# Weights in row slabs, and SiLU over two PSUM banks, in a hybrid attention and SSD layer

## The edit

The SSD weights come as 40 row slabs, 128 rows of up to 1,024 contiguous columns each, instead of 37 column slabs (128 columns of `w_in`, or 64 of `w_out`, over all rows). The casts alternate between VectorE and ScalarE. In the gate projection both halves of a block (`n` = 0 and 1) are multiplied into two neighbouring banks, and one SiLU over 1,024 columns follows.

```diff
+          def load_w2(src2, dst2, bdst, wd):
+              s = wcnt[0] % 2
+              wcnt[0] += 1
+              stv = wst[s][:, 0:wd]
+              S.dma(ldw[s], stv, src2, writes=[bwst[s]])
+              if s == 0:
+                  S.op(DVE, lambda h: h.tensor_copy(out=dst2, in_=stv), reads=[bwst[s]], writes=[bdst])
+              else:
+                  S.op(ACT, lambda h: h.activation(out=dst2, in_=stv, func=AF.Copy), reads=[bwst[s]], writes=[bdst])
...
-                  for c in range(20):
-                      c0 = 4096 + c * 128
-                      load_w(win_d[:, c0:c0 + 128].rearrange("(k p) c -> p k c", p=128), wssd[:, :, c * 128:(c + 1) * 128],
-                             bwssd, (8, 128))
-                  load_w(win_d[:, 6656:6672].rearrange("(k p) c -> p k c", p=128), wssd[:, :, 2560:2576], bwssd, (8, 16))
-                  for c in range(16):
-                      load_w(wout_d[:, c * 64:(c + 1) * 64].rearrange("(k p) c -> p k c", p=128), wout[:, :, c * 64:(c + 1) * 64],
-                             bwout, (16, 64))
+                  for k in range(8):
+                      for (c0, wd) in ((0, 1024), (1024, 1024), (2048, 528)):
+                          load_w2(win_d[k * 128:(k + 1) * 128, 4096 + c0:4096 + c0 + wd], wssd[:, k, c0:c0 + wd], bwssd, wd)
+                  for k in range(16):
+                      load_w2(wout_d[k * 128:(k + 1) * 128, :], wout[:, k, :], bwout, 1024)
...
                       for bb in range(4):
+                          pzz = bank2(2)
                           for n in range(2):
-                              pi = 2 + ((bb * 2 + n) % 2)
-                              pz = bank(pi)
                               for k in range(8):
-                                  S.op(PE, lambda h, k=k: h.matmul(pz, lhsT=HT[:, k, bb * 128:(bb + 1) * 128],
+                                  S.op(PE, lambda h, k=k: h.matmul(bank(2 + n), lhsT=HT[:, k, bb * 128:(bb + 1) * 128],
                                                                    rhs=wssd[:, k, n * 512:(n + 1) * 512], start=(k == 0), stop=(k == 7)),
-                                       reads=[bHT, bwssd], writes=[bPS[pi]])
-                              silu_from_psum(pz, SZ[:, bb, n * 512:(n + 1) * 512], T1[:, n * 512:(n + 1) * 512], bT1,
-                                             [bPS[pi]], [bSZ])
+                                       reads=[bHT, bwssd], writes=[bPS[2 + n]])
+                          silu_from_psum(pzz, SZ[:, bb, :], T1[:, :], bT1, [bPS[2], bPS[3]], [bSZ])
```

## The program it belongs to

```python
hn = rmsnorm(x, norm_w)                        # (16, 4096, 1024)
proj = hn @ w_in                               # w_in: 1024 x 6672
q, k, v, z_sb, z_ssd, xBC, dt_raw = jnp.split(proj, [i1, i2, i3, i4, i5, i6], axis=-1)
...
o_sb = stick_breaking_attention(q, k, v)
y_sb = rmsnorm(o_sb * jax.nn.silu(z_sb), sb_norm_w)
xBC = jax.nn.silu(causal_depthwise_conv(xBC, conv_w, conv_b))
...
y = ssd_chunked(xs, dt, a, Bm, Cm) + D_skip[:, None] * xs
y_ssd = rmsnorm(y * jax.nn.silu(z_ssd), ssd_norm_w)
return x + jnp.concatenate([y_sb, y_ssd], axis=-1) @ w_out    # w_out: 2048 x 1024
```

## The kernel as it stood

| what | value |
|---|---|
| time, median of 3 runs | 13,403.42 us (13,402.51 to 13,430.37) |
| the profiled execution: time; span of its slowest core | 13,420.94 us; 13,419.4 us |
| granted TensorE clock, die 0 and die 1 (share of full speed) | 0.813 and 0.836 |
| busy share of the span: PE, ACT, DVE, POOL | 64%, 60%, 41%, 6% |
| weight loads from `w_in`, from `w_out` (512 KB each), issue to landing | 4.5 us, 4.9 us |
| loads of `x` blocks (512 KB, rows of 4 KB), issue to landing | 4.1 us |
| one ScalarE pass over 128x1024 float32 (L311) | 1,056 ns |
| one VectorE product 128x1024 with a PSUM operand (L766) | 1,221 ns |

### One profiled run, no edit

One profiled execution on the slowest core, in us unless ns is written; L12 is line 12 of the kernel. 1 busy time (PEld: TensorE's weight loads), 2 busy tenths in 40 slices (PEclk: granted clock), 3 DMA queues, 4 the chain that ended last, 5 costly groups with the idle time before them and its releaser, 6 DMA issues.

```text
span 13419.4 us, 133869 instructions; the slowest of 8 cores (13310.0 to 13419.4 us)
## 1 busy us (share of the span) xinstructions
PE 8589.4 (64%) x34936; PEld 3332.4 (25%) x34936; DVE 5560.7 (41%) x6316; ACT 7996.7 (60%) x10374; POOL 759.8 (6%) x400
## 2 busy tenths in 40 slices
PE   4767777777676645555547776776776765454555
PEld 2222222222222212222222222222222222222222
DVE  3333333333333345545533333333333333455455
ACT  4877777777786623223237787787777875232332
POOL 0000000000000000101100000000000000011011
PEclk8988878798998867666668898898998988677766
DMA  2000000000000020010020000000000001200100
GB/s 67 2 9 8 3 9 2 9 9 3 9 2 3 24 67 22 22 44 22 25 73 2 9 5 6 9 2 9 9 3 9 2 3 35 57 22 26 41 22 33
DMA packets 249385, 248.79 MB, mean 19 GB/s; under 512 B 76240, under 2 KB 215632, under 8 KB 248656
## 3 DMA queue, kind: packets, MB, share of 16 engines
q1 hardware_dynamic: 248656, 240.23, 5.8%
HBM read 189.86 MB, written 50.33 MB: 18 GB/s over the span
## 4 chain that ended last, share of the span: by engine, by line
PE 40%; ACT 27%; issue 13%; DVE 12%; DMA 5%; POOL 2%; ACTq 1%; DVEq 0%; SPq 0%; POOLq 0%
ACT s_SP L540 9%; PE ps L428 7%; PE ps L547 7%; ACT s_WR L554 7%; PE ps L525 6%; ACT s_E L535 4%; PE ps L566 4%; PE ps L575 3%; DMA s_xt<-x 2%; PE ps L786 2%; DMA s_wst<-w_in 2%; PE ps L887 2%; PE ps L530 2%; PE ps L619 2%; PE ps L890 1%
## 5 line engine op out<-in xcount | busy, mean ns | idle before, releaser
L558 DVE TENSOR_TENSOR s_W<-s_E,s_WR 128x1024 bf16<-128x1024 f32 (+3 forms) x2304 | 2616.4, 1136 | 4695.4 <-ACT s_WR L554 4231.6
L535 ACT ACTIVATE s_E<-ps 128x1024 f32<-128x1024 f32 (+3 forms) x2304 | 2196.9, 954 | 1318.0 <-PE ps L530 1307.8
L554 ACT ACTIVATE s_WR<-ps 128x1024 bf16<-128x1024 f32 (+3 forms) x2304 | 2201.9, 956 | 572.7 <-PE ps L547 502.7
L540 ACT ACTIVATE s_SP<-s_E 128x1024 bf16<-128x1024 f32 (+3 forms) x2304 | 2269.6, 985 | 11.7
L566 PE MATMUL ps<-s_SP,s_cbf 128*128 128x512 bf16 (+3 forms) x4352 | 1266.2, 374 | 645.8 <-ACT s_WR L554 629.3
L547 PE MATMUL ps<-s_SP,s_cbf 128*128 128x512 bf16 (+3 forms) x4608 | 1368.4, 381 | 350.7 <-ACT s_SP L540 338.3
L575 PE MATMUL ps<-s_W,s_VV 128*128 128x512 bf16 (+3 forms) x4608 | 1351.5, 377 | 345.4 <-DVE s_W L558 345.0
L428 PE MATMUL ps<-s_hnT,s_wbf 128*128 128x512 bf16 x4096 | 1157.1, 422 | 116.6 <-DVE s_ZS L463 43.1
L525 PE MATMUL ps<-s_QPA,s_KT 128*128 128x512 bf16 (+3 forms) x2304 | 904.9, 393 | 477.8 <-ACT s_E L535 426.6
L525 PE MATMUL ps<-s_QPB,s_KT 128*128 128x512 bf16 (+3 forms) x2304 | 918.3, 399 | 0.0
L706 PE MATMUL ps<-s_HT,s_wssd 128*128 128x512 bf16 x1536 | 509.5, 506 | 336.1 <-ACT s_CB L711 336.1
(11 more groups left out here) (122 smaller groups left out, 9123.4 us busy)
## 6 DMA issues: line engine op xcount, KB each, us to landing
s_xt<-x SPq DMA_DIRECT2D x192, 512.0 KB, 4.1
s_wst<-w_in SPq DMA_DIRECT2D x104, 512.0 KB, 4.5
out<-s_xt SPq DMA_DIRECT2D x64, 512.0 KB, 2.9
gscr<-s_GP SPq DMA_DIRECT2D x128, 128.0 KB, 1.8
s_wst<-w_out SPq DMA_DIRECT2D x32, 512.0 KB, 4.9
s_GT<-gscr SPq DMA_DIRECT2D x16, 1024.0 KB, 5.6
s_cbf<-cb SPq DMA_DIRECT2D x1, 640.0 KB, 5.3
s_cf<-cf SPq DMA_DIRECT2D x1, 256.0 KB, 3.0
```

The costliest lines, as they stand in the source:

```text
L535: S.op(ACT, lambda h: h.activation(out=v2(E[i % 3][:, :], i), in_=v2(PZ[s], i), func=AF.Exp), reads=bPZ[s], writes=[bE[i % 3]])
L540: S.op(ACT, lambda h: h.activation(out=v2(SP[s][:, :], i), in_=v2(E[i % 3][:, :], i), func=AF.Ln, bias=1.0), reads=[bE[i % 3]], writes=[bS ...
L554: S.op(ACT, lambda h: h.activation(out=v2(WR[s][:, :], i), in_=v2(PX, i), func=AF.Exp), reads=bPX, writes=[bWR[s]])
L558: S.op(DVE, lambda h: h.tensor_tensor(out=v2(W[s][:, :], i), in0=v2(E[i % 3][:, :], i), in1=v2(WR[s][:, :], i), op=ALU.mult), reads=[bE[i ...
```

## On the chip

Slower: a run takes 1.6% more time than it did.

The changed kernel takes 13,623.36 us (median of 10 runs, 13,580.11 to 13,665.06) against 13,407.34 us for the kernel before: a ratio of 1.0163, 95% interval 1.0142 to 1.0183. It is 216 us slower. The forecast was 13,548 us, in a range of 13,470 to 13,630 us. In most runs the cores of one die are granted a lower clock than those of the other and end later, so that, where small differences count, the mean over the four cores of the die that ends first is given as well (median over the runs; 13,542 us for the change).

What follows compares the result with a forecast made beforehand. The prediction took matmuls and SiLU taking turns in the gate projection, and a load stage wholly on the path, to set the time: +190 - 45, about +145 us, gives 13,548 us, between 13,470 and 13,630 us.

Steps and rivals of the forecast that it cites:

- the gate term: Gate projection, 16 tiles: matmuls and SiLU take turns, a tile goes from about 28 to 40.6 us, about +190 us.
- The step that failed: Load stage of each sequence: row slabs and shared casts take 80 to 90 us instead of about 107, about -45 us together.
- The way to a faster kernel that the prediction named: Gate: high clock kept, +96 us; load stage: 300 GB/s or more, -90 to -110; ends near 13,395 us; faster 0.06.

## Review

### Why the prediction was right about the direction and short in size

**The main cause: one pair of PSUM banks makes TensorE and SiLU take turns.** The prediction said that a fused SiLU needs both banks, that the next block's matmuls must wait for its multiply, and that 16 matmuls then stand in the open. That is what happened. A tile's gate projection went from 28.2 to 42.4 us, 16 times, which is 226 to 230 us on the two slowest cores (211 to 230 over all eight) and covers the measured loss of 216 us (1.0163, interval 1.0142 to 1.0183). When the fused SiLU alternated between two pairs of banks, with all else as in the change, the stretch fell to 25.7 us a tile and the kernel to 0.9960 of the time before (0.9931 to 0.9989). Wide ScalarE passes do save time, as forecast: a block's SiLU takes 4.92 us where two halves took 6.1. They save it only when the matmuls run underneath.

**The size of the gate term was a little low: +190 us forecast, about +228 us measured.** The burst of 16 matmuls was taken at 5.3 us and measured 5.60 us on average (358.5 us busy over 64 bursts), and the pause at 4.85 us where the trace shows 4.89 to 4.96. That makes 4 x (5.60 + 4.96) = 42.2 us a tile. A part of the shortfall is rounding: the forecast's own 40.6 us after and 28 us before differ by 12.6 us, which is +202 us and not +190. The way of sizing it held: the convolution's bursts after pauses of 4.6 to 4.8 us (5.65 us in the trace of the kernel before) were the right stand-in, and a sum with the 3.62 us at the high clock would have given less than half of the loss (4 x (3.62 + 4.96) = 34.3 us a tile, against 28.2).

**The clock is a part of the loss, not the cause of it.** In the trace of the changed kernel a burst runs some 3 to 4 us at a granted clock of 0.50 (1.2 GHz) and ends at a higher one. In the first tile the clock is still at 1.00 (2.4 GHz) through the pause of 4.89 us, falls some 0.3 us into the burst and is back at 1.00 before its end; in the second tile it is at 0.50 already when the burst starts. While it is low, the weight loads ahead of the matmuls follow each other 0.43 us apart, and the 16 matmuls together take 5.30 us or more, against 3.61 us. The Trainium skill, "TensorE: Matmul & The Clock Gate", section "HAM oscillation — how this bites in real kernels", describes such a case: a matmul loop that waits between its bursts has its clock gated back in the wait, and the next burst runs slow. The trace agrees, with pauses of 4.96 us. When 19 idle matmuls filled all but 0.86 us of the pause, the bursts behind them fell to 3.61 us at a granted clock of 1.00, or to 4.36 us in tiles where it stays at 0.81, and the tile went from 42.4 to 37.4 us. So the clock was worth some 5 us of the 14.2 us a tile, and turn-taking made the rest.

**The step that failed: the load stage was to give back 45 us, and gave next to nothing.** The prediction reasoned that longer runs land sooner, and took 80 to 90 us for a stage of 107 us. Measured were pauses of TensorE over that stage of 107.9 and 107.5 us against 108.6 and 107.6 us on the same core, some 2 us less a sequence over all eight, and with the row slabs alone, SiLU as before, the kernel was at 0.9989 of the time before (0.9962 to 1.0017). The loads do cost the DMA engines less (59% busy instead of 74 to 76%), but they were not the limit. A staging buffer is bound for one landing and its cast; with two such buffers the rate was 190 to 193 GB/s with row slabs and 177 to 196 with column slabs. With four buffers, row slabs and the old SiLU it was 303 GB/s, the gap 69 to 70 us, and the kernel 0.9933 of the time before (0.9912 to 0.9955). With four buffers and the old column slabs, it was 205 GB/s, with DMA engines as busy (87%), and a gap of 95 to 102 us. The rows of before could have shown how little the shape was worth. The price of 4.5 us for `w_in` was a median over two phases; in the load stage itself these slabs took some 4.3 us, hardly more than the `x` loads with their rows of 4 KB (4.1 us). Only the `w_out` slabs had something to gain, and they landed some 0.5 us sooner, 16 a sequence and two at a time. About as much went to casts that take 1.06 us on ScalarE where VectorE takes 0.69, and to three more loads (an estimate from these rows). Even at 4.1 us throughout, a slot's cycle of 4.5 + 0.7 us would have shrunk by some 8%, not by a fifth. Why a load of 512 KB takes over 4 us in either shape while at most two are under way stays open.

The Trainium skill, "DMA: Bandwidth & Descriptors", section "Why small descriptors are slow (HBM only)", names a fixed overhead per packet that weighs more the smaller the runs are. The runs agree in direction once the buffers are out of the way: 205 GB/s with runs of 256 and 512 bytes, 303 GB/s with rows of up to 4 KB, at equal DMA share.

**That the time still fell into the range was in part luck.** Both errors pull the same way: the gate term was some 38 us too low, and the load stage was credited with 45 us. The time came out 75 us above the forecast, 7 us under the upper end of the range.

**The way to a faster kernel that the prediction named did not come about.** It needed TensorE to keep its high clock through the pauses (the bursts took 5.60 us on average) and the slabs to stream at 300 GB/s or more. They do reach 303 GB/s, but only with four buffers.

### What to carry to other kernels

Widening an operation over two PSUM banks takes the second buffer away from the producer; count the banks first, and give each side a pair, or the wide form makes the engines take turns (28.2 to 42.4 us a tile here, 25.7 with two pairs). Before reshaping transfers, see whether the DMA engines or the staging buffers set the rate: a DMA share that falls while GB/s stays was the sign of the latter here (0.76 to 0.59 at some 190 GB/s). When pauses are lengthened ahead of matmuls, price the burst from a burst that follows a like pause in the same trace, not from back-to-back ones.

### What was not expected

- A pause of 2.5 us was enough for a slow start. With 11 idle matmuls ahead of it, all at the high clock, the next burst still took 5.30 us; with 0.86 us of pause after 19 idle matmuls it took 3.61 us, and with 1.3 to 1.4 us in the kernel with two pairs of banks also 3.61 us. The length of the pause alone does not decide: in other tiles with 11 idle matmuls, pauses of 2.0 to 2.1 us were followed by bursts of 5.67 us and of 4.36 us, the latter at a steady 0.81.
- In some tiles of every kernel, that before included, the higher level is 0.81 and not 1.00: half a block's eight matmuls in the kernel before then take 2.26 us instead of 1.89. Why is not shown.
- Four loads of 512 KB under way, instead of two, land almost as soon (5.0 us against 4.2 to 4.4) when their rows are long, and much later (8.0 us) when they are 256 or 512 bytes.
- The attention phases, which the change does not touch, differ between two single traces by as much as small changes are worth. On one core TensorE reached the first load stage at 4,644.3 us in the trace of the changed kernel and at 4,673.5 us in that of the kernel before. Such a difference says nothing of a change, and the stage that was changed has to be measured by itself.
